# A hybrid decoder block on eight cores: unit four among the chunk states, an own buffer for x0's squares, x pieces loaded ahead of FIR, and the last section's tiles and h2 sums moved

### Which function is being tuned?

```python
mod = silu(c) @ w_ada + b_ada
sh1, sc1, g1, sh2, sc2, g2 = split(mod, 6)             # section 5 is g2
h = rmsnorm(x, norm1_g) * (1 + sc1) + sh1
q, k, v, u, gate_a, gate_s = split(h @ w_in + b_in)
y_attn = sliding_window_attention(q, k, v, sinks, bias) @ w_attn_proj
z = gelu(s5_ssm(u))                                    # complex diagonal state space layer
y_ssm = (z * sigmoid(z @ w_glu + b_glu)) @ w_ssm_proj
x = x + g1 * ((sigmoid(gate_a) * y_attn + sigmoid(gate_s) * y_ssm) @ w_out)
h2 = rmsnorm(x, norm2_g) * (1 + sc2) + sh2
x = x + g2 * (square(relu(h2 @ w_ff1)) @ w_ff2)
return rmsnorm(x, final_g)
```

### Which lines change?

In the front, TensorE's chunk states of units zero to three are taken in three parts with tiles of section 0 between them, and the fourth part stands between the two projections of unit four. VectorE and ScalarE scale unit four's x after two of the four state copies instead of after all four. The squares of x piece 0 go to a buffer of their own (`sq0`), and piece 0's column sums come ahead of unit seven's. The stores of `rot` and `WC` and the load of the last block change their places in SyncE's queue. Three of the `xt` pieces are loaded before FIR. Section 5's eight tiles move to later groups: 0 to 3 in the output projection, 4 to 7 in the first product, where they pass through weight buffers 3 and 4. Two spreads and their roots come one group later. The sums over `h2` of the second product begin one unit later.

```diff
-ADA_WO = {3: 0, 9: 1, 13: 2, 18: 3, 26: 4, 30: 5}
-ADA_F1 = {22: 6, 26: 7}
+ADA_0 = ((0, ), (1, ), (2, ), (3, ), (), (6, ), (7, ), ())
+ADA_WO = {9: 0, 13: 1, 20: 2, 27: 3}
+ADA_F1 = {7: 4, 19: 5, 23: 6, 27: 7}
+H2_SUMS = ((), (0, ), (1, ), (2, ), (3, 4), (5, ), (6, ), (7, ))
-    sqb = [sqp, sqp] + [buf("sqb", RC, [128, 16, 256], F32)] * 2
+    sqb = [buf("sq0", RA, [128, 16, 256], F32), sqp] + [buf("sqb", RC, [128, 16, 256], F32)] * 2
# SyncE
-            if n == 3:
+            if n == 4:
                 e.wait_ge(d_rot.sem, d_rot.at(0))
                 e.dma_start(out=ROT_d, in_=flat(rotb, 4)).then_inc(rot_out.sem, rot_out.up(0, 16))
+        e.wait_ge(d_wc.sem, d_wc.at("all"))
+        e.dma_start(out=WC_d, in_=flat(WCb, 5)).then_inc(wc_out.sem, wc_out.up(0, 16))
...
             if n == 1:
-                e.wait_ge(d_wc.sem, d_wc.at("all"))
-                e.dma_start(out=WC_d, in_=flat(WCb, 5)).then_inc(wc_out.sem, wc_out.up(0, 16))
+                e.wait_ge(x_in[1].sem, x_in[1].at((0, 1)))
                 e.wait_ge(mm_z.sem, mm_z.at((("pre", 0), 3)))
                 load(xlast[:], dram["xl"], xl_in, 0)
...
+            if p == 0:
+                e.wait_ge(mm_z.sem, mm_z.at((("pre", 1), 3)))
+                for i in range(3):
+                    load(xtb[i][:], dram["xt"][i // 2][:, i % 2 * 1024:i % 2 * 1024 + 1024], xt_in[i], i)
             e.wait_ge(d_scan.sem, d_scan.at(p))
             load(flat(FIR, 4), FIR_d, fir_in, p)
-            for i in range(0 if p else 16):
-                if i >= 3:
-                    e.wait_ge(a_sq.sem, a_sq.at(("xt", i - 3)))
+            for i in range(3, 3 if p else 16):
+                e.wait_ge(a_sq.sem, a_sq.at(("xt", i - 3)))
# GpSimd
-                    for n in {2: (0, ), 3: (1, 2), 6: (3, ), 7: (4, 5)}.get(T, ()):
-                        ada(5, n, range(NSLOT) if n < 3 else (0, 1, 2))
+                    for n in {3: (0, 1), 6: (2, ), 7: (3, )}.get(T, ()):
+                        ada(5, n, range(NSLOT) if n < 2 else (0, 1, 2))
-                    if p == 0 and gq == 0 and j >= 6:
-                        ada(5, j, (4, ))
+                    if p == 0 and gq == 0:
+                        for n in {3: (4, ), 6: (5, ), 7: (6, 7)}.get(j, ()):
+                            ada(5, n, (3, ) if n == 4 else (4, ))
# TensorE
+                if (n, g2) == (4, 0):
+                    stage_a(("pre", 0), 0, 3, up[0])
+            if n == 7:
+                ada_cols(0, 5)
+                partial(("m", 0), sqb[0], 256)
+                cols(("m", 0), 2)
             partial(("p", n), sqp, 256)
-            ada(0, n, 5)
+            for n2 in ADA_0[n]:
+                ada(0, n2, 5)
             if n == 3:
...
-                for c in range(4):
+                for c in range(3):
                     stage_a(("pre", 0), 0, c, up[0])
+                    if c < 2:
+                        ada(0, 4 + c, 5)
+        spread(("m", 0), dgx, 2, (a_rsb, ("m", 0)))
         cols(("p", 7), 2)
-        ada_cols(0, 5)
         spread(("p", 7), dgx, 2, (a_rsb, ("p", 7)))
-        partial(("m", 0), sqb[0], 256)
-        cols(("m", 0), 2)
         partial(("m", 1), sqb[1], 256)
-        spread(("m", 0), dgx, 2, (a_rsb, ("m", 0)))
...
-                        if ig - 1 in SP_F1:
-                            n = SP_F1[ig - 1]
+                        if ig - 2 in SP_F1:
+                            n = SP_F1[ig - 2]
                             spread(("x", n), dgm, 2, (a_rsb, ("x", n)), 6)
# ScalarE
-                for c in range(4):
+                for c in range(2):
                     z_out(("pre", 0), 0, c)
                 scale_half(4)
+                z_out(("pre", 0), 0, 2)
                 square_p(4)
+                z_out(("pre", 0), 0, 3)
                 scale_half(5)
...
+            if n == 6:
+                row(0, 5)
+                a.wait_ge(x_in[0].sem, x_in[0].at((0, 0)))
+                a.wait_ge(d_wc.sem, d_wc.at("all"))
+                square4(("m", 0), xst[0], sqb[0])
             rstd(("p", n), 2, rsb[n % 2][:])
...
-        h_out(0)
+        h_out(0, ACT_KC[:4])
+        part_out(("m", 1), 256)
+        root7(("m", 1), 2, rt[1])
+        h_out(0, ACT_KC[4:6])
         a.wait_ge(d_up.sem, d_up.at((7, 1)))
         rstd(("m", 1), 2, rsb[1][:])
+        h_out(0, ACT_KC[6:])
# VectorE
-                for c in range(4):
+                for c in range(2):
                     z_out(("pre", 0), 0, c)
                 scale_half(4)
+                for c in range(2, 4):
+                    z_out(("pre", 0), 0, c)
                 scale_half(5)
...
             def h2_sums(kc):
                 if kc == 0:
-                    done("f2", 0, 0, "M2")
+                    done("f2", 0, 0, "M6")
...
-                if gq == 0:
-                    h2_sums(j)
+                for kc in () if gq else H2_SUMS[j]:
+                    h2_sums(kc)
...
-                        if ig == 28:
+                        if ig == 29:
                             make_mod(5, 5)
```

More of the change, by code:

```diff
@@ L1050, in pe @@
                             ada(5, ADA_F1[ig], 5)
-                        if ig == 27:
+                        if ig == 28:
                             ada_cols(5, 5)
-                        if ig - 1 in SP_F1:
-                            n = SP_F1[ig - 1]
+                        if ig - 2 in SP_F1:
+                            n = SP_F1[ig - 2]
                             spread(("x", n), dgm, 2, (a_rsb, ("x", n)), 6)
@@ L1170, in act, with h_out @@
                 scale_half(n + 2)
-            rstd(("p", n), 2, rsb[n % 2][:])
[L1172 to L1177, removed]
+            if n == 6:
[3 more added lines that the diff above has]
+                square4(("m", 0), xst[0], sqb[0])
+            rstd(("p", n), 2, rsb[n % 2][:])
         part_out(("m", 0), 256)
         root7(("m", 0), 2, rt[0])
+        part_out(("p", 7), 256)
+        a.wait_ge(wc_out.sem, wc_out.at(0))
+        rstd(("m", 0), 2, rsb[0][:])
+        root7(("p", 7), 2, rt[1])
         a.wait_ge(x_in[1].sem, x_in[1].at((0, 1)))
         square4(("m", 1), xst[1], sqb[1])
-        rstd(("m", 0), 2, rsb[0][:])
-        part_out(("m", 1), 256)
-        root7(("m", 1), 2, rt[1])
+        rstd(("p", 7), 2, rsb[1][:])
         a.wait_ge(d_mod.sem, d_mod.at(0))
-        a.wait_ge(wc_out.sem, wc_out.at(0))
-        def h_out(n):
-            for kc in ACT_KC:
+        def h_out(n, kcs=ACT_KC):
+            for kc in kcs:
                 affine(0, n, kc, xst[n % 2])
-            a_h.counts[(0, n, 15)] = a_h.n
+            if kc == ACT_KC[-1]:
+                a_h.counts[(0, n, 15)] = a_h.n
         na = 16
@@ L1400, in act @@
                     if p == 0:
-                        if ig == 26:
+                        if ig == 27:
                             row(5, 5)
-                        if ig - 2 in SP_F1:
-                            x_root(SP_F1[ig - 2])
+                        if ig - 3 in SP_F1:
+                            x_root(SP_F1[ig - 3])
                         if ig in X_F1:
@@ L1842, in dve @@
             up_out(n)
-        diag(("p", 7), 2, rt[1], dgx)
-        tree_level(0, 3)
+        diag(("m", 0), 2, rt[0], dgx)
         make_mod(0, 5)
@@ L1849, in dve @@
         tt(shb[:, :, 1], mo(0), shb[:, :, 0], S).then_inc(d_cv.sem, d_cv.up("shb"))
-        up_out(7)
-        diag(("m", 0), 2, rt[0], dgx)
-        tree_level(0, 4)
         v.wait_ge(a_rsb.sem, a_rsb.at(("m", 0)))
         scaled(0, 0, xst[0], rsb[0][:])
+        diag(("p", 7), 2, rt[1], dgx)
+        h_kc(0)
+        up_out(7)
         diag(("m", 1), 2, rt[1], dgx)
-        v.wait_ge(wc_out.sem, wc_out.at(0))
-        h_kc(0)
+        tree_level(0, 3)
         v.wait_ge(a_rsb.sem, a_rsb.at(("m", 1)))
@@ L1860, in dve @@
         h_kc(1)
-        for s_ in range(5, 7):
+        for s_ in range(4, 7):
             tree_level(0, s_)
@@ L2276, in dve @@
                             if p == 0:
+                                v.wait_ge(mm_ada.sem, mm_ada.at((5, 4)))
                                 for i in range(2):
```

### What does the profiler show before the change?

The page is one execution under the profiler, slowest core; times in us unless marked ns, Lnnn a source line. Parts: engine busy times, 40 slices in busy tenths (PEclk is TensorE's granted clock), DMA queues, the critical chain, the costliest instruction groups (busy, mean ns, idle before and its releaser), DMA issues.

```text
span 3203.3 us, 51372 instructions; the slowest of 8 cores (3183.0 to 3203.3 us)
## 1 busy us (share of the span) xinstructions
PE 3004.8 (94%) x16812; PEld 1434.9 (45%) x16812; DVE 2142.8 (67%) x4309; ACT 967.3 (30%) x2125; POOL 199.4 (6%) x332
## 2 busy tenths in 40 slices
PE   2677999999999999999999999999999999999996
PEld 1454444444444444444444545454444444444443
DVE  7667756557454677767678486557454877677788
ACT  2455255650244112031132145550132022130221
POOL 1510000000000000000000000000000000000000
PEclk9988999999999999999999999999999999999998
DMA  9984666979977444454465962335524444444444
GB/s 188 208 212 163 106 139 131 177 134 192 189 140 151 88 91 87 85 92 81 91 140 110 216 122 54 67 54 148 111 45 76 83 91 81 93 85 88 92 81 131
DMA packets 60543, 377.05 MB, mean 118 GB/s; under 512 B 6016, under 2 KB 14208, under 8 KB 25088
## 3 DMA queue, kind: packets, MB, share of 16 engines
q0 software_dynamic: 37584, 267.67, 47.6%
q1 hardware_dynamic: 22704, 106.11, 10.2%
HBM read 613.09 MB, written 28.31 MB: 200 GB/s over the span
## 4 chain that ended last, share of the span: by engine, by line
PE 83%; DVE 6%; DMA 5%; issue 3%; ACT 3%; DVEq 0%; POOL 0%; ACTq 0%; SPq 0%; POOLq 0%
PE pb L964 42%; PE pb L887 13%; PE pb L1017 9%; PE pb L618 5%; PE pb L931 4%; DMA ring_a<-w_ada 2%; PE pb L935 2%; DMA xq<-x 1%; PE pb L846 1%; PE pb L898 1%; PE pb L909 1%; PE pb L848 1%; PE pb L636 1%; ACT hh L1348 1%; PE pb L743 1%
## 5 line engine op out<-in xcount | busy, mean ns | idle before, releaser
L887 PE MATMUL pb<-h,ring 128*128 128x512 bf16 x2048 | 463.1, 379 | 0.0
L1460 DVE SCALAR_TENSOR_TENSOR xr<-pb,mod,xr 128x512 f32<-128x512 f32 x320 | 239.3, 748 | 179.3 <-PE pb L1017 124.3
L887 PEld LDWEIGHTS pb<-h,ring 128*128 128x128 bf16 x2048 | 199.1, 98 | 239.5
L1452 DVE TENSOR_TENSOR A<-rl 128x512 bf16<-128x512 f32 x160 | 110.7, 692 | 224.7 <-ACT rl L1395 123.0
L964 PE MATMUL pb<-A,ring 128*128 128x512 bf16 x1024 | 233.3, 381 | 9.5 <-DVE rl L1452 6.2
L1452 DVE TENSOR_TENSOR rl<-pb,rl 128x512 f32<-128x512 f32 x224 | 154.1, 688 | 131.0 <-PE pb L964 121.8
L1388 ACT ACTIVATE rl<-pb 128x512 f32<-128x512 f32 x112 | 66.5, 593 | 568.5 <-PE pb L964 568.4
L1017 PE MATMUL pb<-hh,ring 128*128 128x512 bf16 x1024 | 227.1, 381 | 6.9 <-ACT hh L1348 6.9
L964 PE MATMUL pb<-sum,ring 128*128 128x512 bf16 x1024 | 232.9, 379 | 0.3 <-DVE sum L1452 0.3
L964 PE MATMUL pb<-A,wsum 128*128 128x512 bf16 x1024 | 232.6, 380 | 0.6 <-DVE xr L1460 0.5
L1452 DVE TENSOR_TENSOR wsum<-ring 128x1024 bf16<-128x1024 bf16 x336 | 228.8, 682 | 0.0
(11 more groups left out here) (327 smaller groups left out, 4305.7 us busy)
## 6 DMA issues: line engine op xcount, KB each, us to landing
ring<-w POOLq DMA_DIRECT2D x128, 1024.0 KB, 8.3
ring_a<-w_ada POOLq DMA_DIRECT2D x48, 1024.0 KB, 14.7
xst<-xp SPq DMA_DIRECT2D x8, 2048.0 KB, 17.9
ring<-w_ga POOLq DMA_DIRECT2D x16, 1024.0 KB, 10.7
ring<-w_gs POOLq DMA_DIRECT2D x16, 1024.0 KB, 10.1
xr<-x SPq DMA_DIRECT2D x8, 2048.0 KB, 15.1
ring<-w_o POOLq DMA_DIRECT2D x16, 1024.0 KB, 12.2
out<-xr SPq DMA_DIRECT2D x32, 512.0 KB, 5.2
```

What stands on the lines that cost most here:

```text
L887: mm = t.matmul(pb[s_ % 2][:], lhsT=ring[i][:, kc, mc * 128:(mc + 1) * 128], rhs=h[p][:, kc, hf * 512:(hf + 1) * 512], start=kc == 0, stop ...
L1452: return v.tensor_tensor(out=out, in0=in0, in1=in1, op=op)
L1460: return v.scalar_tensor_tensor(out=out, in0=in0, scalar=sc, in1=in1, op0=op0, op1=op1)
```

### How long did it take before?

| | |
|---|---|
| time, median of 3 (lowest to highest) | 3206.63 us (3204.84 to 3206.94) |
| the profiled execution's own time / its span | 3205.19 us / 3203.3 us |
| TensorE busy (PE) | 3004.8 us, 94% |
| VectorE busy (DVE) | 2142.8 us, 67% |
| ScalarE busy (ACT) | 967.3 us, 30% |
| GpSimd busy (POOL) | 199.4 us, 6% |
| the chain that ended last | PE 83%, DVE 6%, DMA 5%, issue 3%, ACT 3% |
| TensorE busy from 0 to 300 us | 170.1 us |
| TensorE busy from 300 to 1600 us | 1272.0 us |
| granted TensorE clock, 150 to 200 / 200 to 250 us | 0.80 / 0.83 |
| DMA busy share, 150 to 200 / 200 to 250 us | 0.77 / 0.98 |

### What was expected?

TensorE bounds the kernel, busy 3004.8 of 3203.3 us, so only its gaps can be won. 5 + 8 + 6 + 6.2 + 3.5 + 4.5 = 33 us, less one for tiles, gives 3174 us, range 3160 to 3192.

### What happened to the run time?

New time over old: 0.996, so close to no change.

The changed kernel takes 3193.3 us (median of 6 runs, 3190.7 to 3195.8); the kernel before takes 3206.8 beside it. The ratio is 0.996, interval 0.9945 to 0.9975. That is some 13.5 us faster, where 32.6 were forecast, and it lies above the range. Timed again on another chip, the ratio was 0.9961 (0.9946 to 0.9976).

A forecast was written before the change was run, and what follows sets the result against it.

The forecast's parts named there:

- section 5's tiles, put at 1 us: Last section's tiles, three of them passing through one buffer: one microsecond taken back from the gain.
- Gates, forecast 6 us and 1.5 of pace: Gates: early x load removes about 6 of TensorE's 7.8 us wait for ScalarE's copies; 1.5 for slow matmuls after gaps.
- Second product, forecast 6.2 and 1.5 us: MLP's second product: h2 sums one unit later no longer wait for x stores, 6.2 us; 1.5 for slow matmuls after.
- Front, forecast 5 and 8 us: Front: 5 us in the gap before unit four, 8 us in the gap before the first key group.
- The first step: Front, before unit four: x scaled before the last two state copies and one state stage inside the unit, 5 us.
- The second step: Front, gap ending with second x piece: reordered store and loads, own squares buffer, earlier root and spread give 8 us.
- First product, forecast 3.5 and 1.5 us gained and 1 lost: Later spread gives 3.5 of 4.0 us, 1.5 for slow matmuls after the gap; 1 back for tiles sharing a buffer.
- a way to the other side: Front piece lands 15 us late, last section's tiles each some 3 us late: 3215 us; slower given 0.04.

### Why the forecast gain was too large

**What made the kernel faster.** Mainly the operand sums over `h2` of the MLP's second product, which begin one unit later and no longer hold up VectorE with their wait for the stores of pass 1's x pieces: with these sums alone put back the kernel took 3196.0 us instead of 3188.2, and the stretch from the second product to pass 1 688.2 us instead of 679.9. Next come the first three pieces of pass 1's x, loaded ahead of FIR, whose place is worth 6.1 us of the gates (409.5 with them behind FIR again, 403.4 with the change); in the time the difference is 4.7 us, which is not clear of the noise. The front gives 3.2 us, near the noise too: with the front alone put back the kernel took 3191.4, and the first score matmul started 1.3 to 1.7 us later. The gain fell short because section 5's tiles, put at 1 us, cost 7 to 8 in the first product, and because the front gave at most 4 of the forecast 13.

**Gates, forecast 6 us and 1.5 of pace: right in kind, a bit large.** The early load of the x pieces was to end TensorE's wait for ScalarE's copies. It did, and the cores' median of the stage fell by 5.2 us. The forecast took the wait of the slowest core, 5.9 us at its longest; on the eight cores it was 1.1 to 6.3. On the slowest core alone the stage fell from 410.9 to 403.1 us, 7.8, as forecast.

**Second product, forecast 6.2 and 1.5 us: right.** The later h2 sums were to remove TensorE's wait for VectorE. The stage fell by 6.9 us. The pace behind a wait is part of it: 8 matmuls took 3.57 us after the wait of 5.85 us, where 8 before it took 1.89, with the sums put back. Here the slowest core's row could stand for all: before, the wait was 4.1 to 6.4 us on every core.

**Front, forecast 5 and 8 us: wrong, 1 to 4 came.** The first step gave unit four, scaled earlier and with a state stage inside it, 5 us. It was right up to the start of the unit, some 7 us sooner. It failed in taking 5 us of that as the unit's gain. The fourth state stage stands between the unit's halves, with a pause of 2.40 us in it and the copies of its result behind it, and the halves themselves ran slowly: 5.05 and 5.32 us for 32 matmuls that take 3.67 in the units after, at a granted clock of 0.79 from 166 to 182 us and 1.00 from 182 to 200. So unit five starts only 2.7 us sooner. The second step gave the gap before the first key group 8 us, and failed by naming one wait, ScalarE's for the second x piece, as the gap's end. That wait had stood on five of the eight cores, with 0.2 to 2.6 us. It did go: the squares of piece 1 started at 228.8 instead of 232.5 us on the slowest cores. But on TensorE the sums of these squares stand behind the spread of unit seven, and VectorE makes that spread's diagonal only after it has scaled x piece 0. This order is the change's own, in lines that the diff above leaves out; before, unit seven's diagonal came first. TensorE waited 4.94 us there, and piece 1's sums ended at 238.1 us against 237.2 before. What is left of the gain comes after that, in the shorter way from those sums to the key group (12.5 us against 17.2). With the diagonal ahead of the scaling the sums ended at 234.1 us, and with the tree levels behind unit five's diagonal unit seven started 4.7 us sooner. In neither case did the key group start sooner (251.3 and 254.5 us against 250.6). The first lost its gain to a slower VectorE beside GpSimd's memsets (5.12 us for what takes 2.02), the second to x piece 0, which did not land sooner with the DMA queues full. Several chains of nearly one length run here, on VectorE, ScalarE and the queues, and the forecast let one of them end alone. What the front would give with all of them shortened was not tried.

**First product, forecast 3.5 and 1.5 us gained and 1 lost: wrong, 6 lost.** The spread of x's roots, one group later, did remove TensorE's wait for its diagonal, from 3.5 us to 0.4 at most. But that wait had stood on four of the eight cores only, with 1.9 to 4.2 us, the three slowest among them. With section 5's tiles of `w_ada` put back and the later spread kept, the stage fell from 125.4 to 120.5 us on the slowest core, the 5 us of the forecast, and from 121.8 to 120.0 by the medians. The step that failed is the one microsecond for section 5's tiles through one buffer. A tile could only be asked for when the one before had been used. The one that cost most was there 19.7 us later, while TensorE came back for it after four groups, some 14 us. On the slowest core TensorE waited 2.29 and 4.18 us for two tiles and then ran at a slower pace for another 3.6. With the tiles alone put back the first product took 120.0 us instead of 127.0 to 128.1, so the term put at 1 us measured 7 to 8 in this stage; the kernel took 3184.2 us instead of 3188.2. The buffer alone does not make the wait: the next tile through it landed in 10.3 us and was not waited for. The late one was asked for 3 us behind a load of weights; that this is why it was late was not tested by itself. The forecast had named this wait as a way to the other side, with 3 us for each tile, but left it out of its sum.

The Trainium skill, page "DMA: Bandwidth & Descriptors", section "Issuing engines are not separate DMA queues", says that transfers started by different engines run on the same 16 DMA engines and interleave. This case agrees: with section 0's tiles taken late, GpSimd asked for the key and value weights beside the x pieces that SyncE asks for, and piece 1 was in 7.4 us later on the core read.

**In sum.** By the cores' medians the front fell short by 9.3 us, the first product by 10.3, the gates by 2.3 and the second product by 0.8, together 22.7. The time fell short by 19. On the slowest core of each trace the front fell short by 8.4 and the first product by 10.7, while the gates and the second product came as forecast: 7.8 us for 7.5, and 7.3 for 7.7.

### What carries over to other kernels?

When a gap ends with a wait, look at what each in-order engine has placed between that wait and the work behind the gap; the next item in its list becomes the new end, and here VectorE's order, the memsets and the loads each became one. A buffer that a series of tiles passes through one at a time needs its load time between two uses, and that is the load time at that place in the queue: 19.5 us just behind a load of weights was too long for 14 us of work, 10.3 us a little later was not. And size a term by the wait on all cores: here the three slowest cores had both the gates' and the spread's wait, removing them is worth what the next core allows, and after the change another core is the slowest.

### What did the runs show of the hardware?

Beside a memset on GpSimd some of VectorE's work took longer by most of the memset's length. Six pieces of `h` (scalar form, f32 to bf16 in SBUF) took 5.12 us with two memsets of 2.0 us beside them and 2.02 us without, and it was so on every core; and at the start of the kernel after, VectorE's scalar operation on 48 columns, whose like take 0.19 us, lasts as long as the memset beside it:

```profile
13.51 7.08 DVE L1477 TENSOR_SCALAR t<-ang 128x48 f32<-128x48 f32 x1 [0.51 <-ACT mag L1119]
13.57 6.97 POOL L466 MEMSET WCb<- 128x8192 bf16 x1
```

The Trainium skill, page "GPSIMD Engine Reference", section "Specifications", says that GpSimd shares its SBUF interfaces with VectorE and names the forms that contend. These rows agree with it in kind, though no row tells in which of its forms VectorE's scalar operation ran. Operations with two inputs in SBUF, which the page names too, took no longer beside these memsets: `tre<-Z,scr` (f32, 128x128) took 0.36 us within the memsets of the change's second timing, and 0.36 behind them with unit seven's diagonal first. No run took a memset away, so the cause is argued and not shown.
